# A token's routing matrix as one float32r matmul over two gate halves

## What was changed

The gate is split into a float32r high part `ghi` and a low part `glo`. ScalarE writes two scaled copies of each token's column one-hot side by side (eight activations for a group in place of four), and TensorE multiplies the row one-hot with both in one float32r matmul of 256 columns (four for a group, over two banks, in place of four float32 matmuls of 128 columns). `take_group` now copies only the high halves into `gst`, in two instructions, one for each bank; VectorE then adds the low halves from PSUM in a new `add_low`, which signals that the banks are free (`g_evac`), and which stands at the end of VectorE's step j for group j-2.

```diff
-        gT = small("gT", [P, TD])
-        hot1 = small("hot1", [P, 2, 4, P])
-        hot2w = small("hot2w", [P, 2, 4, P])
+        ghi = small("ghi", [P, TD], F32R)
+        glo = small("glo", [P, TD])
+        hot1 = small("hot1", [P, 2, 4, P], F32R)
+        hot2w = small("hot2w", [P, 2, 4, 2, P], F32R)
...
-        ps_g = (ps[2], ps[4])
+        ps_g = (ps[2:4], ps[4:6])
...
                 for k in range(4):
-                    mm = pe.matmul(ps_g[s][:, k * P:(k + 1) * P], hot1[:, s, k], hot2w[:, s, k],
-                                   start=True, stop=True)
+                    mm = pe.matmul(ps_g[s][k // 2][:, k % 2 * 2 * P:(k % 2 + 1) * 2 * P], hot1[:, s, k],
+                                   hot2w[:, s, k].rearrange("p c k -> p (c k)"), start=True, stop=True)
...
                 for k in range(4):
-                    sc2 = act.activation(hot2w[:, s, k], hot2[:, s, k], ACT.Copy,
-                                         scale=gT[:, bass.ds(4 * g + k, 1)])
+                    tok = bass.ds(4 * g + k, 1)
+                    act.activation(hot2w[:, s, k, 0], hot2[:, s, k], ACT.Copy, scale=ghi[:, tok].bitcast(F32))
+                    sc2 = act.activation(hot2w[:, s, k, 1], hot2[:, s, k], ACT.Copy, scale=glo[:, tok])
...
                 act.wait_ge(g_full, GT * t + g + 1)
-                act.activation(gst[:].rearrange("p (k t) -> p t k", t=RT)[:, bass.ds(4 * g, 4), :],
-                               ps_g[s][:].rearrange("p (t k) -> p t k", t=4), ACT.Copy).then_inc(g_evac, 1)
+                for c in range(2):
+                    gh = act.activation(gst[:].rearrange("p (k t) -> p t k", t=RT)[:, bass.ds(4 * g + 2 * c, 2), :],
+                                        ps_g[s][c][:].rearrange("p (t h k) -> p t h k", t=2, h=2)[:, :, 0], ACT.Copy)
+                gh.then_inc(g_hi, 1)
...
-            dve.tensor_copy(gT[:], ps_s[0][:, 0:TD])
+            dve.tensor_copy(ghi[:], ps_s[0][:, 0:TD])
...
+            dve.tensor_tensor(glo[:], ps_s[0][:, 0:TD], ghi[:].bitcast(F32), ALU.subtract)
...
+            def add_low(t, g):
+                dve.wait_ge(g_hi, GT * t + (g + 1))
+                for c in range(2):
+                    at_t = gst[:].rearrange("p (k t) -> p t k", t=RT)[:, 4 * g + 2 * c:4 * g + 2 * c + 2, :]
+                    low = ps_g[g % 2][c][:].rearrange("p (t h k) -> p t h k", t=2, h=2)[:, :, 1]
+                    al = dve.tensor_tensor(at_t, at_t, low, ALU.add)
+                al.then_inc(g_evac, 1)
...
                         one_hots(t, j)
                     if with_dot:
                         next_dot()
+                    if 2 <= j < GT + 2:
+                        add_low(t, j - 2)
```

More of the change, by code:

```diff
@@ L357, in build @@
         g_full = sem("g_full")
+        g_hi = sem("g_hi")
         g_evac = sem("g_evac")
@@ L1025, in _ @@
             act.sem_inc(evac5, 2)
-            act.sem_inc(g_evac, 2)
             act.sem_inc(yn_ok, 2)
@@ L1299, in _ @@
             dve.sem_inc(sc_free, 2)
+            dve.sem_inc(g_evac, 2)
             dve.sem_inc(evac6, 2)
@@ L1529, in _ @@
             dve.wait_ge(picks_full, 1)
-            dve.tensor_copy(gT[:], ps_s[0][:, 0:TD])
+            dve.tensor_copy(ghi[:], ps_s[0][:, 0:TD])
             dve.tensor_copy(i1T[:], ps_s[1][:, 0:TD])
             dve.tensor_copy(i2T[:], ps_x[:, 0:TD])
+            dve.drain()
+            dve.tensor_tensor(glo[:], ps_s[0][:, 0:TD], ghi[:].bitcast(F32), ALU.subtract)
             dve.drain()
```

## What the kernel has to compute

```python
ids  = ...                                  # (token, head, 16): i1 * 128 + i2
g    = softmax(best)                        # gates of the picks
h    = gelu(einsum('td,thkd->thk', xb, u_tab[ids]))
y    = einsum('thk,thkd->td', g * h, v_tab[ids])
```

## Baseline

| | before |
|---|---|
| median of 3 runs | 3936.49 us |
| profiled execution, its own time | 3941.06 us |
| its span | 3939.3 us |
| TensorE matmul busy (PE) | 3877.5 us, 98% |
| VectorE busy (DVE) | 2601.6 us, 66% |
| ScalarE busy (ACT) | 1414.4 us, 36% |
| mean granted clock of TensorE | 0.995 |
| chain of work that ended last | PE 95%, DVE 2%, ACT 2%, DMA 1% |
| one `hi_part` (L992, ACT) | 1060 ns |
| one `lo_part` on DVE (L1551) | 1223 ns |
| one `dot` on DVE (L1562) | 2285 ns |
| window 1940 to 1980 us, inside a routed half tile: busy | PE 40.00, DVE 28.80, ACT 28.77 us |
| window 1860 to 1900 us, mostly without routing: busy | PE 40.00, DVE 27.61, ACT 11.43 us |

### One profiled run, no edit

How to read it: one execution, slowest core, us unless ns; L and a number is a source line. 1 busy time by engine, 2 the same in 40 slices (tenths; PEclk the granted TensorE clock), 3 DMA queues, 4 the chain that set the end, 5 groups by cost and what they waited for, 6 DMA issues and landing times.

```text
span 3939.3 us, 58036 instructions
## 1 busy us (share of the span) xinstructions
PE 3877.5 (98%) x20433; PEld 3549.7 (90%) x20433; DVE 2601.6 (66%) x3713; ACT 1414.4 (36%) x1984; POOL 1192.6 (30%) x584
## 2 busy tenths in 40 slices
PE   8999999999998999999999999999999999999999
PEld 7888888878886889999999999999999999999777
DVE  3555555534314899577777777659888888888642
ACT  4334443341124222546446446322222222222442
POOL 4444444434442446321221221102221212122233
PEclk9999999999999999999999999999999999999999
DMA  4222222223433224587887887968887878787332
GB/s 155 97 98 99 93 93 102 97 106 132 157 120 115 96 100 152 219 332 264 315 335 263 317 334 262 375 233 322 309 298 294 308 295 298 290 312 270 116 104 77
DMA packets 206083, 822.76 MB, mean 209 GB/s; under 512 B 16944, under 2 KB 107184, under 8 KB 118576
## 3 DMA queue, kind: packets, MB, share of 16 engines
q1 hardware_dynamic: 137648, 515.62, 36.6%
q0 software_dynamic: 36864, 268.45, 17.5%
q10 hardware_dynamic: 31488, 37.76, 2.7%
HBM read 754.66 MB, written 67.11 MB: 209 GB/s over the span
## 4 chain that ended last, share of the span: by engine, by line
PE 95%; DVE 2%; ACT 2%; DMA 1%; ACTq 0%; issue 0%; DVEq 0%; SPq 0%
PE bank L604 30%; PE bank L605 30%; PE bank L606 30%; PE bank L848 2%; PE bank L647 1%; DVE sc L1366 1%; PE bank L666 1%; DMA raw<-ws 1%; PE bank L694 0%; PE bank L805 0%; ACTq L1020 0%; ACT whi L992 0%; ACT ahi L1021 0%; PE bank L684 0%; PE bank L960 0%
## 5 line engine op out<-in xcount | busy, mean ns | idle before, releaser
L992 ACT ACTIVATE whi<-raw 128x1024 fp32r<-128x1024 f32 x784 | 827.2, 1060 | 2294.3 <-PE bank L606 1715.7
L604 PE MATMUL bank<-ahi,whi 128*128 128x384 f32 (+1 forms) x3968 | 1460.1, 368 | 27.5 <-DVE alo L1315 8.1
L605 PE MATMUL bank<-alo,whi 128*128 128x384 f32 (+1 forms) x3968 | 1439.1, 363 | 0.0
L606 PE MATMUL bank<-ahi,wlo 128*128 128x384 f32 (+1 forms) x3968 | 1438.8, 363 | 0.0
L575 POOL TENSOR_TENSOR wlo<-raw,whi 128x1024 fp32r<-128x1024 f32 x316 | 790.2, 2504 | 1065.0 <-ACT whi L992 1036.3
L604 PEld LDWEIGHTS bank<-ahi,whi 128*128 128x128 f32 x3968 | 748.4, 189 | 120.3 <-issue 36.1
L606 PEld LDWEIGHTS bank<-ahi,wlo 128*128 128x128 f32 x3968 | 748.2, 189 | 77.2
L605 PEld LDWEIGHTS bank<-alo,whi 128*128 128x128 f32 x3968 | 749.0, 189 | 72.4 <-issue 0.5
L1551 DVE TENSOR_TENSOR wlo<-raw,whi 128x1024 fp32r<-128x1024 f32 x472 | 576.0, 1223 | 298.7 <-ACT whi L992 287.9
L604 PE MATMUL bank<-xwhi,whi 128*128 128x384 f32 x2048 | 685.6, 335 | 6.7 <-ACT hst L1188 6.7
L605 PE MATMUL bank<-xwlo,whi 128*128 128x384 f32 x2048 | 685.4, 335 | 0.0
(11 more groups left out here) (203 smaller groups left out, 2712.3 us busy)
## 6 DMA issues: line engine op xcount, KB each, us to landing
raw<-ws SPq DMA_DIRECT2D x394, 1024.0 KB
gelu_spill<-hst ACTq DMA_DIRECT2D x128, 192.0 KB
route_spill<-gst SPq DMA_DIRECT2D x24, 1024.0 KB
hg<-gelu_spill SPq DMA_DIRECT2D x64, 384.0 KB
hg<-route_spill SPq DMA_DIRECT2D x64, 384.0 KB
gate_spill<-gout ACTq DMA_DIRECT2D x32, 256.0 KB, 2.1
gl<-gate_spill SPq DMA_DIRECT2D x32, 256.0 KB, 2.7
xin<-xT SPq DMA_DIRECT2D x8, 512.0 KB, 8.4
```

Source lines behind the costliest of these rows:

```text
L604: pe.matmul(ps_out, hi, xh, start=first, stop=False)
L605: pe.matmul(ps_out, hi, xl, start=False, stop=False)
L606: return pe.matmul(ps_out, lo, xh, start=False, stop=last)
L992: act.activation(whi[:, s], raw[:, s // 2, s % 2], ACT.Copy).then_inc(hi_done, 1)
```

## Timing with the edit

New time over old: 1.0818, so slower.

| | before | after |
|---|---|---|
| median, us | 3937.37 (3936.02 to 3939.61, 4 runs) | 4260.74 (4257.77 to 4262.33, 4 runs) |
| ratio | | 1.0818, 95% interval 1.0804 to 1.0833 |
| span of the profiled execution, us | 3939.3 | 4258.4 |
| PE / DVE / ACT busy, share of span | 98 / 66 / 36% | 93 / 64 / 35% |
| mean granted clock of TensorE | 0.995 | 0.972 |

What follows compares the result with a forecast made beforehand. TensorE bounded the kernel where the change acts, but a ScalarE and VectorE loop would take 8.9 us a block against 5.14. Six tiles losing 46 us each, 276 us, gave 4210 us, range 4110 to 4310.

Steps and rivals of the forecast that it cites:

- The main cause: In routed blocks, add_low closes a loop of waits between ScalarE and VectorE: 8.9 us a block against 5.14; slower, chance 0.93.
- routed halves: Tile parts where TensorE routes one group of four tokens behind each weight block: forecast 128 us against 82, six tiles.
- What the new matmul is worth: TensorE's routing: four float32r matmuls take about 0.46 us against 0.88, giving back 0.42 us x 96 groups, 40 us.
- The terms of the turn: One turn of the ScalarE and VectorE loop, added up link by link from hi_part to signals: 8.9 us a block.
- The two adds: VectorE's add_low twice in each turn: about 0.4 us, judged by 548 ns for 384 elements.
- the two takes: ScalarE's two copies of a group out of PSUM in each turn: about 1.25 us.
- the eight scalings: ScalarE's scaled copies of the one-hots in each turn: 0.32 us each, 2.5 us.
- the 0.3 us of signals: Signals between the engines, counted as a link of their own in each turn: 0.3 us.
- The sum: Whole kernel: six tiles lose 46 us each in their routed half, 276 us, and nothing gives the loss back.
- the other halves keep TensorE's pace: The tile halves without routing stay at TensorE's pace; all the forecast loss lies in the routed halves.
- The clock: Lower granted clock, TensorE waiting for half of each routed stretch, could worsen it; the range's upper end allows a little.
- The way to the other side: One-hots already ahead cover VectorE's wait, ScalarE under 5 us a block: 40 us won, 3896 us; faster, chance 0.04.

## Looking back

### Why the prediction was right, and what it missed

**The main cause, confirmed.** The prediction said that the new low-part add on VectorE closes a ring with ScalarE, in which each engine's next step waits for the other's last: scaling of the one-hots, weight high part, take out of PSUM, low-part add, weight low part, next one-hots, and again the scaling. It is so. A turn measured 9.37 and 8.18 us in turn, mean 8.78 (forecast 8.9), where a block had taken 5.14 us; TensorE waited 234 us for the adds. With every instruction kept and the add only moved in VectorE's order, one step later and ahead of the dot product for the gathered tokens, the kernel took 4047.59 us, 213 us less than the 4260.74 of the change. With the add left out it took 4032.92 us. So of the 323 us of loss, about 213 are the place of the add, and 15 the add itself where it stands best.

**The other terms.** The four more scalings for a group cost 117 us (4032.92 against 3915.78 us with them left out too; 97 of it in the routed halves, 21 between them), and the matmul's new form, with the take in two instructions, gives back 21 (3915.78 against 3936.83). 213 + 15 + 117 - 21 is 324. These are the parts in the order in which they were taken away; in another order a part can differ.

**What the new matmul is worth.** Forecast: a route falls from 0.88 to 0.46 us, 40 us in all. The first is right, 0.47 us measured. The second was mis-sized, 21 us: with the rest of the change away, a ring of scalings, weight high part, weight low part and one-hots is left, 4.83 and 4.92 us in turn, above TensorE's 4.66. It was there before and just hidden below 5.14 us. The prediction did not see it, nor that the four more scalings alone lengthen it to 6.00 us. That is why leaving out the add did not bring the time back to that of the kernel before.

**The terms of the turn.** That 8.9 us came so near the measured 8.78 is in part luck. The two adds were put at 0.8 us and took 1.22, as one of 256 elements averaged 708 ns and not 0.4 us; the two takes were put at 1.25 us and took 1.06, the eight scalings at 2.5 and took 2.35, and the 0.3 us of signals was already inside the measured spacings. The misses cancel. Halving the scalings with the add in its place (4142.07 us, one run) took 98 us off the routed halves, 1.17 us from each of 14 turns in six tiles, which shows that they are links of the ring, one for one.

**The sum.** Forecast 276 us, measured 323. Two steps are behind the 47 us. The routed halves lost 49.3 us each and not 46 (20 us in six). The forecast counts 128 us against 82 from a tile's first block, which is 124 against 78 from its first route, 4.3 us later; measured were 125.8 against 76.5. And "the other halves keep TensorE's pace" failed: five of these stretches grew from 358.3 to 382.3 us. In them ScalarE stands still before the first scaling of a tile, with the one-hots long ready. These are its waits from 2000 to 2035 us of the changed kernel (engine, line, what ended the wait, us in total, times, longest):

```profile
ACT whi L994 <- DMA raw<-ws: 14.8, 3, 5.6
ACT hot2w L1171 <- issue: 5.9, 1, 5.9
```

This wait, which no semaphore ends, sums to 21.9, 20.7, 20.5 and 22.5 us in the four kernels with eight scalings for a group, and to 5.9 to 6.0 us in the kernel before and in the three with four. The stretches follow: 377 to 382 us against 356 to 361. TensorE pays for it: in the changed kernel its first route of a tile waited five times for the scalings, 20.9 us in all; in the kernel before it did not wait for them. It comes at the jump back of ScalarE's tile loop. On the first pass, which is entered without it, the wait is 0.97 us in all eight kernels; on the four others it is 4.3 to 6.3 us with eight scalings and 1.2 to 1.3 with four. The trace also shows what arrives meanwhile. This is the queue of instruction fetches (packets, MB, share of the DMA engines' time) in the changed kernel, in the wait from 2021.4 to 2026.4 us and over the tiles from 1950 to 2500 us:

```profile
q14 instruction: 1, 0.01, 0.4%
...
q14 instruction: 15, 0.12, 0.1%
```

In each of the 16 long waits of the four kernels with eight scalings one such packet starts, about 1.7 us before the scaling; in the four kernels with four, no instruction is fetched from 1950 to 2500 us. So it is the longer program of ScalarE: with eight scalings in its loop it fetches instructions again at each jump back. The queue does not name its engine, so that the packet is ScalarE's is read from its time. The Trainium skill, Runtime: NRT & Kernel Launch, Instruction fetch mechanics, says that a taken branch to a place outside the instruction window has to fetch it before it goes on; the trace agrees. From which length of the loop on it happens, no run here isolates.

**The clock.** The prediction left room for a lower granted clock. In the changed kernel it fell in the routed halves, to 0.85 on the mean of one, and cost them nothing by itself. Windows of that kernel (from and to, length, busy us and instructions of PE, PEld, DVE, ACT, POOL, then granted clock, DMA share, GB/s):

```profile
1828.00:1951.00 123.00, 85.74 (x407) 81.11 (x405) 67.18 (x91) 65.67 (x164) 6.56 (x7) 0.85 0.39 133
...
1909.00:1913.00 4.00, 4.00 (x15) 4.00 (x14) 3.89 (x5) 2.19 (x8) 0.00 (x0) 0.50 0.52 182
...
1916.80:1920.80 4.00, 4.00 (x23) 3.81 (x24) 2.06 (x3) 1.80 (x7) 0.00 (x0) 1.00 0.36 152
```

At 0.50 (1.2 GHz) the block still ended before the next route was allowed, at 1916.67 after a wait of 1.00 us. All 78 routes from the fourth of each tile on waited so, 0.52 us at least. It did cost where TensorE was itself a link: with the add one step later but still behind the dot (4128.13 us), every second block had no wait and took 6.16 us, against 4.66 for a block at 1.00.

**The way to the other side.** The forecast gave a small chance to a gain of 40 us, if one-hots that already lie ahead cover VectorE's wait. That needed an order that this change does not have; and even with the add left out the kernel was 2.4% slower.

### What to carry to other kernels

Before adding a wait to an engine's program, write down what stands behind it in that engine's order and follow it to what the awaited engine itself waits for; where the way closes, all its links add up, and the place of the wait matters more than its work (213 us against 15 us here). Then look for the next shorter ring: a pace of 5.14 us hid one of 4.83 to 4.92. The gain of the matmul ended there, and the repair ended at the same ring once eight scalings had made it 6.00 us. An operation whose result no ring needs, as the dot here, belongs behind what another engine waits for, not ahead of it.

### What the runs showed of the hardware

- Four float32r matmuls of 256 columns took 0.47 us, 0.12 each, where eight float32 instructions of 128 columns took 0.88, 0.11 each (two for one matmul): twice the columns for about the same time per instruction.
- An add on VectorE of 256 elements, one operand from PSUM, the other and the result in SBUF at a stride of 64 elements, took 708 ns, more than the 548 ns of one of 384 elements without the stride. Whether it is the stride was not isolated.
- At the jump back of its loop over the tiles ScalarE stood 1.2 to 1.3 us before the first scaling with four scalings for a group, and 4.3 to 6.3 us with eight, then always with an instruction fetch in the wait.
